# On two of eight cores: convolution gate weights in parts, x rows' residual by tile, shorter steps in the attention's plan

## The chip, the cores and the metric

The kernel runs on the 8 cores of one Trainium2 chip (trn2), one program for all. Each core has five engines: PE (TensorE, matmuls), DVE (VectorE), ACT (ScalarE), POOL (GpSimd) and SP (SyncE), with 16 DMA engines beside them. The metric is device time in microseconds (us) of the slowest core, as the median of several runs.

## What is computed

One decoder layer on x of shape (2, 8192, 1024): a gated feed-forward half step, a mixer, and a second feed-forward half step. The mixer is

```python
proj = h @ w_in
q, k, v, u, b_gate, c_gate, g_attn, g_conv = split(proj)
...  # dilated attention of 3 groups x 4 heads on q, k, v gives o (512 wide)
y_attn = o @ w_attn_branch
conv = conv3(c_gate * u)                    # 3 taps, 1024 channels
y_conv = (b_gate * conv) @ w_conv_branch
merged = sigmoid(g_attn) * y_attn + sigmoid(g_conv) * y_conv
out = merged @ w_out                        # x += gate2 * out
```

## The kernel before

**Who does what.** Each batch of 8192 rows is spread over four cores. Every core owns 1920 rows (15 tiles of 128) and first computes a halo of earlier rows that its attention needs. Cores 0 and 4 have the start of their sequence: they have no halo, and take the first 512 rows as a fifth block beside their own four. The program calls that block XTG (index 4), and its rows the x rows. `either` picks one of two instruction streams by core (`core % 4 == 0` is the stream with x rows, `G.x` in the code), so the two streams have plans of their own. The change is in the plan of cores 0 and 4.

**The plan.** `order_of_work` writes a list of steps; every engine walks the same list and does its part of each step, in that order. Lanes (`spawn`, `tick`) weave side tasks between TensorE steps by a planned clock: after each step a lane says how many planned microseconds must pass before its next one. The `yield 1.6` in `attend` are such numbers. They set an order and nothing at run time.

**Attention.** A head's steps are 8 of `score` and `pv`, then for the x rows `xscore` (scores; ACT exponentiates, POOL masks at L1995) and `xpv` (TensorE; DVE adds the result to its sums). After every third head comes `den`, five divisions by the denominators: a matmul, a logarithm and an exponential on ACT (L1486, L1488), and a product on DVE (L1699).

**Convolution.** For each of 8 chunks `fc` of 128 channels, TensorE makes `cc` and `cu`, DVE multiplies them (`xc`) and applies the three taps (`taps`, L1739 and L1747), TensorE makes `cb`, and DVE multiplies it with the taps' result (L1761; for the x rows L1759, into `stX`, which POOL writes to HBM as `cvs`). `cb` goes round four PSUM banks, so the fifth `cb` waits for the first one's product. The normed x rows lie in `hX`, the upper quarter of buffer C; the x rows' sums `caccX`, products `xcX` and `stX` lie in the quarter below it.

**Gates.** For each block `tb` and each of 8 output chunks `o`, TensorE computes `bgate` for the attention (b = 0, weights `wga`), `branch`, then `bgate` for the convolution (b = 1, weights `wgc`) and its `branch`; ACT takes tanh, DVE combines. `wga` fills the lower half of C and `wgc` the upper half: 2048 KB each as bf16, loaded by POOL (L1937) from f32. `wgc` is loaded whole after the last `cvs`. Behind it in POOL's row stand `wout` (the output weights, L1951, scaled on DVE at L1768 before their use) and the residual rows of block 0.

**Output and second feed-forward.** `wo` multiplies the merged rows by `wout`, DVE adds the residual (L1791). The x rows' residual `x1x` is one load of 2048 KB (L1828), waiting for the last `bgate`, since it lands in the lower half of C. Then come the loads of the first feed-forward weights (L1884). The norms `f` of blocks 1 and 2 send their rows through DMA transposes that SP issues in pairs, the second of a pair waiting for the first (L2035, L2037); DVE scales what arrives (L1564).

Of the kernel before, what the change touches and what calls it, by code (L numbers as in the profile page):

```python
# [16 lines left out]
KC = 8  # L17
# [3 lines left out]
OWN_T = 15  # L21
# [134 lines left out]
class Norm:  # L156
# [3 lines left out]
    def __init__(self, run, tg):  # L160
        self.run, self.tg = run, tg
        self.ss = {"h1": 0, "h2": 1, "o1": 2, "o2": 3, "f": 4}[run]
        li = {"h1": 0, "o1": 0, "h2": 1, "o2": 1, "f": 2}[run]
        self.acol, self.scol = 16 * li, 16 * li + 8
        self.folded = run == "f" and tg < 3
        self.nt = 4 if run[0] == "h" else TILES[tg]


def order_of_work(G):
# [317 lines left out]

    def attend(a):
        yield 1.6
        for s in range(11):  # L490
            if s >= 3:
                P.put("pv", a, s - 3, us=8 * 128 / 2400.0)
            if s < 8:
                P.put("score", a, s, us=8 * 128 / 2400.0)
            yield 1.6
        if G.x:
            for part in range(2 if HEADS[a][0] == 0 else 1):
                P.put("xscore", a, part, us=0.4)
            yield 3.2
            P.put("xpv", a, us=0.5)  # L500
            yield 1.6
        if HEADS[a][0] == GS[-1]:
            for tb in range(G.tbs):
                P.put("den", a, tb, us=MM)
                yield 1.6
# [60 lines left out]
    def conv_b(fc):  # L566
        for tb in range(G.tbs):
            P.put("cb", fc, tb, us=8 * MM)
            P.tick()
        if G.x:  # L570
            P.load("cvs%d" % (fc % 2), "cvs", fc)

    for fc in range(KC):
        conv_uc(fc)
        if fc == 1:
            P.finish(atts[NHEAD - 1])
            P.load("wab", "wab")
            P.load("wcb", "wcb")
        if fc >= 1:
            conv_b(fc - 1)  # L580
            ring_load()
            if fc == 1:
                P.load(*("wga", "wga") if G.x else ("wgc", "wgc"))
    for tb in range(G.tbs):
        P.put("taps", KC - 1, tb)
    conv_b(KC - 1)
    if G.x:
        P.load("wgc", "wgc")
# [20 lines left out]
    for tb in range(G.tbs):  # L609
# [17 lines left out]
        if G.x:  # L627
            if tb in (1, 2):
                P.load("xr%d" % tb, "xr", tb)
            if tb == 3:  # L630
                spawn_f(0)
            if tb == XTG:
                P.load("xx", "x1x")
# [35 lines left out]
def build_nc():  # L669
# [70 lines left out]
    SHARED = {"xx": "h2s1", "cvs0": "h2s2", "cvs1": "h2s3", "xr1": "h2h1", "xr2": "h2h2"}  # L740
# [3 lines left out]
    def programs(G, P):  # L744
# [20 lines left out]
        xX = C[:, 0:8192].bitcast(F32).rearrange("p (n d) -> p n d", n=4)  # L765
        hX2 = C[:, 8192:12288].rearrange("p (k t) -> p k t", k=KC)

        def row_of(run, tg, i):
            if tg == XTG:
                return xX[:, i, :]  # L770
            return xbuf[:, (12 if run in (0, "h1", "h2") and G.x else 4 * tg) + i, :]
# [70 lines left out]
        caccX = C[:, 8192:9216].bitcast(F32)  # L842
        xcX = C[:, 9216:10272].bitcast(F32).rearrange("p (n q) -> p n q", n=16)
        stX = [C[:, 10272 + i * 512:10784 + i * 512] for i in range(2)]
# [135 lines left out]
        taps_to = lambda fc, tb: tap_fc * fc + (tap_fc if tb == XTG else 5 + 3 * tb)  # L980
# [68 lines left out]
        def tensor(pe):  # L1049
# [21 lines left out]
            for kind, key, n in P.steps:  # L1071
# [240 lines left out]
                elif kind == "cb":  # L1312
                    fc, tb = key
                    s = (NHEAD + fc) % 3
                    if tb == 0:
                        pe.wait_ge(DS["ring%d2" % s], at["ring", NHEAD + fc, 2])
# [12 lines left out]
                elif kind in ("bgate", "branch", "wo"):  # L1329
# [11 lines left out]
                    if kind == "bgate":  # L1341
                        tb, o, b = key
                        if tb == 0 and o == 0:
                            pe.wait_ge(DS["wgc" if b else "wga"], 16)
                        if tb == XTG and o == 0 and b == 0:
                            pe.wait_ge(DS["xr1"], 16)
# [28 lines left out]
        def scalar(act):  # L1375
            for kind, key, n in P.steps:
# [124 lines left out]
                elif kind == "bgate":  # L1501
                    tb, o, b = key
                    act.wait_ge(S["bgate"], n)
                    if n > 4:
                        act.wait_ge(S["merge"], (n - 1) // 2 - 1)
                    act.activation(out=tab[2 * (o % 2) + b][:, 0:WIDE[tb]], in_=pss[turn_of[(kind, *key)] % 7][:, 0:WIDE[tb]], func=AF.Tanh,  # L1506
                                   scale=0.5).then_inc(S["tanh"], 1)

        def vector(dve):
# [5 lines left out]
            for kind, key, n in P.steps:  # L1515
# [266 lines left out]
                elif kind == "wo":  # L1782
                    i, hf = key
                    x = row_of(2, i // 4, i % 4)[:, hf * 512:(hf + 1) * 512]
                    if i % 4 == 0 and hf == 0:
                        if i // 4 == XTG:
                            dve.wait_ge(DS["xx"], at["x1x",])
                        else:
                            dve.wait_ge(DS["x%d" % (i // 4)], at["x1", i // 4])
                    dve.wait_ge(S["wo"], n)  # L1790
                    tt(out=x, in0=pss[turn_of[(kind, *key)] % 7][:], in1=x, op=ALU.add).then_inc(S["wadd"], 1)  # L1791

        def gpsimd(pool):
# [6 lines left out]
            for kind, key, n in P.steps:  # L1800
# [24 lines left out]
                elif kind == "x1x":  # L1825
                    pool.wait_ge(DS["xx"], at["xxs",])
                    pool.wait_ge(S["bgate"], total["bgate"])
                    pool.dma_start(out=xX, in_=x1s_d[:, OWN_T:OWN_T + 4, :]).then_inc(DS[n], 16)  # L1828
# [95 lines left out]
                elif kind in ("wga", "wgc"):  # L1924
                    b = kind == "wgc"
                    if G.x and b:
                        for i in range(2):
                            pool.wait_ge(DS["cvs%d" % i], 16 * total["cvs%d" % i])
                    elif G.x:
# [7 lines left out]
                    pool.dma_start(out=wg_all[:, int(b)], in_=kp(win_d[:, 7680 + 1024 * b:8704 + 1024 * b])).then_inc(DS[n], 16)  # L1937
                elif kind == "wab":
# [10 lines left out]
                elif kind == "wout":  # L1949
                    pool.wait_ge(S["tap"], tap_fc * KC)  # L1950
                    pool.dma_start(out=wout, in_=kp(wout_d)).then_inc(DS[n], 16)  # L1951
# [220 lines left out]
```

## Time and profile before

| what | us |
|---|---|
| median of 3 runs | 2279.62 (2278.15 to 2282.47) |
| the profiled execution's own time | 2288.07 |
| its span on the slowest core, core 0 | 2286.5 |
| core 4 in the same execution | 2280.8 |
| the longest of the other six cores, core 7 | 2236.6 |
| PE busy on core 0 | 2039.7 (89% of the span) |

All rows below are of core 0. A row of a timeline gives the start, the duration, the engine, the line, the operation with its tiles, how many instructions are merged, and in brackets how long the engine was idle before and what ended that. PE shows the pipelined matmuls, PEld the loading of weights into the array. L1051 is a helper's line, shared by all matmuls, so matmuls are told apart by their tiles and sizes.

### The profile page before, as it was taken

What the parts mean: (1) busy time and instruction counts of PE and PEld (TensorE: products, weight loads), DVE (VectorE), ACT (ScalarE), POOL (GpSimd) and SP (SyncE); (2) the same over time, 40 slices, a digit from 0 to 9 for tenths busy, and PEclk for the clock granted to TensorE, in tenths of its full rate; (3) what the DMA queues carried; (4) which work ended last, traced back from release to release, by engine and by line L of the source; (5) the groups of instructions that cost most, each with busy time, mean ns of one, the idle gap of its engine ahead of it and who ended that gap; (6) DMA issues with size and microseconds to landing.
All of it is one profiled execution on the core that took longest, in us unless ns stands there. A gap on an engine that the chain in (4) does not pass through costs nothing.

```text
span 2286.5 us, 32628 instructions; the slowest of 8 cores (2218.4 to 2286.5 us)
## 1 busy us (share of the span) xinstructions
PE 2039.7 (89%) x10625; PEld 980.1 (43%) x10792; DVE 998.1 (44%) x1809; ACT 559.4 (24%) x985; POOL 493.3 (22%) x614
## 2 busy tenths in 40 slices
PE   2376689999999998989989995999977999999998
PEld 1132234444444454545444442445433444444444
DVE  1032344444445554545456662433334444544443
ACT  2002121111113676766731111111221111111110
POOL 3123212011103454646541100000141111101000
PEclk8687799999999999999999997999998999999999
DMA  9977646445506843343327315011152412414012
GB/s 169 214 97 115 102 87 95 65 58 82 92 1 161 121 52 45 50 50 46 42 32 117 33 22 113 1 56 56 47 111 53 56 26 33 63 17 56 1 74 103
DMA packets 244491, 160.60 MB, mean 70 GB/s; under 512 B 161632, under 2 KB 225248, under 8 KB 242528
## 3 DMA queue, kind: packets, MB, share of 16 engines
q0 software_dynamic: 145984, 122.71, 34.1%
q1 hardware_dynamic: 98336, 35.71, 7.7%
q8 instruction: 96, 1.57, 0.3%
q14 instruction: 75, 0.61, 0.1%
HBM read 202.69 MB, written 22.02 MB: 98 GB/s over the span
## 4 chain that ended last, share of the span: by engine, by line
PE 81%; DMA 9%; issue 3%; POOL 2%; DVE 2%; ACT 2%; SPq 1%; ACTq 0%; DVEq 0%; POOLq 0%
PE ps L1051 81%; DMA Dw<-ffn_w_gate 2%; DMA C<-w_ada 2%; DMA B<-B 2%; DMA C<-w_in 1%; DMA x1s<-A 1%; POOL Dw L1884 0%; DMA B<-C 0%; ACT C L1418 0%; POOL C L1967 0%; ACT Dw L1459 0%; DMA A<-xh 0%; DVE Dw L1581 0%; ACT A L1486 0%; POOL C L1995 0%
## 5 line engine op out<-in xcount | busy, mean ns | idle before, releaser
L1051 PE MATMUL ps<-B,Dw 128*128 128x512 bf16 (+2 forms) x5085 | 1121.7, 374 | 112.3 <-DMA Dw<-ffn_w_gate 59.1
L1051 PEld LDWEIGHTS ps<-B,Dw 128*128 128x128 bf16 x5152 | 502.3, 99 | 656.3 <-issue 162.1
L1051 PE MATMUL ps<-Dw,E 128*128 128x512 bf16 x1637 | 382.4, 386 | 28.9 <-DVE Dw L1581 21.4
L1570 DVE TENSOR_TENSOR E<-ps,E 128x512 bf16<-128x512 f32 (+1 forms) x220 | 146.1, 665 | 599.9 <-PE ps L1051 566.0
L1440 ACT ACTIVATE E<-ps 128x512 f32<-128x512 f32 (+1 forms) x220 | 126.3, 575 | 1055.9 <-PE ps L1051 1052.0
L1575 DVE TENSOR_TENSOR A<-ps,A 128x512 f32<-128x512 f32 x408 | 275.6, 689 | 70.7 <-PE ps L1051 70.0
L1051 PEld LDWEIGHTS ps<-Dw,E 128*128 128x128 bf16 x1672 | 162.7, 99 | 238.7 <-issue 59.1
L1051 PE MATMUL ps<-C,Dw 128*128 128x512 bf16 x800 | 185.8, 381 | 8.6 <-DVE A L1761 7.0
L1051 PE MATMUL ps<-B,C 128*128 128x512 bf16 (+1 forms) x629 | 146.3, 373 | 20.2 <-DMA C<-w_in 19.6
L1884 POOL DMA_DIRECT2D Dw<-ffn_w_gate x60 | 42.4, 707 | 470.5 <-PE ps L1051 469.6
L1051 PEld LDWEIGHTS ps<-C,Dw 128*128 128x128 bf16 x832 | 80.1, 98 | 95.8 <-issue 8.7
L1774 DVE SCALAR_TENSOR_TENSOR Dw<-Dw,ps 128x512 f32<-128x512 f32 (+1 forms) x80 | 52.8, 661 | 140.2 <-PE ps L1051 136.3
L1506 ACT ACTIVATE Dw<-ps 128x512 f32<-128x512 f32 (+1 forms) x80 | 46.1, 576 | 239.7 <-PE ps L1051 223.6
L1051 PEld LDWEIGHTS ps<-B,C 128*128 128x128 bf16 x640 | 63.2, 99 | 90.9 <-issue 23.6
L1600 DVE CAST Dw<-ps 128x480 bf16<-128x480 f32 (+3 forms) x76 | 40.8, 555 | 125.8 <-PE ps L1051 125.8
L1449 ACT ACTIVATE Dw<-ps 128x480 bf16<-128x480 f32 (+1 forms) x120 | 69.2, 576 | 88.0 <-PE ps L1051 87.8
L1974 POOL TENSOR_TENSOR Dw<-Dw,E 128x512 bf16<-128x512 bf16 x64 | 74.0, 1157 | 69.3 <-ACT Dw L1469 68.9
L1051 PE MATMUL ps<-A,Dw 128*128 128x512 bf16 (+1 forms) x377 | 88.4, 369 | 0.4
L1459 ACT ACTIVATE Dw<-ps,cols 128x480 f32<-128x480 f32 (+1 forms) x120 | 79.6, 664 | 22.4 <-PE ps L1051 22.1
L1462 ACT ACTIVATE Dw<-Dw 128x480 f32<-128x480 f32 (+1 forms) x120 | 73.1, 609 | 11.0
L1051 PE MATMUL ps<-E,Dw 128*128 128x512 bf16 x297 | 68.7, 379 | 0.4
L1051 PEld LDWEIGHTS ps<-Dw,A 128*128 128x128 bf16 x768 | 54.3, 98 | 28.9 <-issue 4.5
(149 smaller groups left out, 1393.3 us busy)
## 6 DMA issues: line engine op xcount, KB each, us to landing
Dw<-w_in POOLq DMA_DIRECT2D x60, 256.0 KB, 6.2
Dw<-ffn_w_down POOLq DMA_DIRECT2D x58, 256.0 KB, 5.4
C<-w_ada POOLq DMA_DIRECT2D x24, 512.0 KB, 7.4
Dw<-ffn_w_gate POOLq DMA_DIRECT2D x48, 256.0 KB, 5.1
Dw<-ffn_w_up POOLq DMA_DIRECT2D x48, 256.0 KB, 5.5
x1s<-A POOLq DMA_DIRECT2D x4, 2048.0 KB, 8.1
out<-A SPq DMA_DIRECT2D x15, 512.0 KB, 2.6
A<-xo POOLq DMA_DIRECT2D x3, 2048.0 KB, 43.5
```

Source lines behind the costliest of these rows:

```text
L1051: return pe.matmul(out, lhsT=lhsT, rhs=rhs, start=first, stop=final)
L1440: act.activation(out=sgb[b][:, 0:w], in_=pss[b][:, 0:w], func=AF.Silu).then_inc(S["silu"], 1)
L1449: act.activation(out=sqb[(n - 1) % 2][:, 0:nc_], in_=pss[1 + (n - 1) % 3][:, 0:nc_], func=AF.Square).then_inc(S["square"], 1)
L1459: act.activation(out=r, in_=pss[4][:, 0:nc_], func=AF.Ln, scale=(1.0 if what == "q" else 1.0 / 128), bias=(cols[:, 57:58] if what == "q" e ...
L1462: act.activation(out=r, in_=r, func=AF.Exp, scale=-0.5).then_inc(S["rr"], 1)
L1506: act.activation(out=tab[2 * (o % 2) + b][:, 0:WIDE[tb]], in_=pss[turn_of[(kind, *key)] % 7][:, 0:WIDE[tb]], func=AF.Tanh, scale=0.5).then ...
L1570: tt(out=hid[u.hb][:, j, 0:u.n], in0=pss[2 + j % 2][:, 0:u.n], in1=sgb[j % 2][:, 0:u.n], op=ALU.mult).then_inc(S["hid"], 1)
L1575: tt(out=x, in0=pss[down_bank(u, n)][:], in1=x, op=ALU.add).then_inc(S["xadd"], 1)
L1600: dve.tensor_copy(out=dst, in_=shape(pss[0][:, 0:nc_])).then_inc(S["vcopy"], 1)
L1774: stt(out=t_, in0=t_, scalar=1.0, in1=pss[turn_of[(kind, *key)] % 7][:, 0:WIDE[tb]], op0=ALU.add, op1=ALU.mult).then_inc(S["gated"], 1)
L1884: pool.dma_start(out=W[u.s][:, 2 * q:2 * q + 2, 0:u.nj * 128], in_=kp(w[q * 256:(q + 1) * 256, c])).then_inc(DS[n], 16)
L1974: pool.tensor_tensor(out=pt, in0=pt, in1=MT[HEADS[a][0]], op=ALU.mult).then_inc(S["masked"], 1)
```

## The change

All of it is for cores 0 and 4.

- The attention's plan has 1.3 for 1.6 between steps, and 4.0 for 3.2 between `xscore` and `xpv`.
- In the last convolution chunk the x block comes first, in `taps` and in `cb` (`conv_order`), and its `cvs` is issued right after its `cb`.
- `wgc` is split. Its first half (rows 0 to 511 of w_in) is loaded right behind `wga`; the second half, which lands on `hX`, comes in four parts `wk` of 256 columns, the first waiting for the x block's last `cb`. Each `bgate` with an even `o` waits for its part.
- To free the place for the first half, `caccX`, `xcX` and `stX` move to buffers E and Dw. `wout` waits in addition for the x block's last product, and two tanh of the first gates wait for the `cvs` writes and for the last products.
- The residual of the x rows comes as four loads of one tile. Tile 0 goes to a free row of A and waits for the last `branch` of block 3; tiles 1 to 3 wait for the last `bgate`, as before.

```diff
+
+
+def conv_order(G, fc):
+    return (XTG, 0, 1, 2, 3) if G.x and fc == KC - 1 else range(G.tbs)
...
+    gap = 1.3 if G.x else 1.6
+
     def attend(a):
-        yield 1.6
+        yield gap
...
-            yield 1.6
+            yield gap
         if G.x:
             for part in range(2 if HEADS[a][0] == 0 else 1):
                 P.put("xscore", a, part, us=0.4)
-            yield 3.2
+            yield 4.0
             P.put("xpv", a, us=0.5)
-            yield 1.6
+            yield gap
...
             for tb in range(G.tbs):
                 P.put("den", a, tb, us=MM)
-                yield 1.6
+                yield gap
...
     def conv_b(fc):
-        for tb in range(G.tbs):
+        for tb in conv_order(G, fc):
             P.put("cb", fc, tb, us=8 * MM)
+            if tb == XTG:
+                P.load("cvs%d" % (fc % 2), "cvs", fc)
             P.tick()
-        if G.x:
-            P.load("cvs%d" % (fc % 2), "cvs", fc)
...
             if fc == 1:
-                P.load(*("wga", "wga") if G.x else ("wgc", "wgc"))
-    for tb in range(G.tbs):
+                if G.x:
+                    P.load("wga", "wga")
+                P.load("wgc", "wgc")
+    for tb in conv_order(G, KC - 1):
         P.put("taps", KC - 1, tb)
     conv_b(KC - 1)
     if G.x:
-        P.load("wgc", "wgc")
+        for i in range(4):
+            P.load("wk%d" % i, "wk", i)
...
                 spawn_f(0)
+                P.load("xx", "x1x", 0)
             if tb == XTG:
-                P.load("xx", "x1x")
+                for i, buf in ((1, "xy"), (2, "xr1"), (3, "xr2")):
+                    P.load(buf, "x1x", i)
...
-        xX = C[:, 0:8192].bitcast(F32).rearrange("p (n d) -> p n d", n=4)
+        xX = C[:, 0:6144].bitcast(F32).rearrange("p (n d) -> p n d", n=3)
         hX2 = C[:, 8192:12288].rearrange("p (k t) -> p k t", k=KC)
 
         def row_of(run, tg, i):
             if tg == XTG:
-                return xX[:, i, :]
+                return xX[:, i - 1, :] if i else xbuf[:, 15, :]
...
-        caccX = C[:, 8192:9216].bitcast(F32)
-        xcX = C[:, 9216:10272].bitcast(F32).rearrange("p (n q) -> p n q", n=16)
-        stX = [C[:, 10272 + i * 512:10784 + i * 512] for i in range(2)]
+        caccX = E[:, 6688:7712].bitcast(F32)
+        xcX = Dw[:, 10240:11296].bitcast(F32).rearrange("p (n q) -> p n q", n=16)
+        stX = [Dw[:, 9216 + i * 512:9728 + i * 512] for i in range(2)]
...
-        taps_to = lambda fc, tb: tap_fc * fc + (tap_fc if tb == XTG else 5 + 3 * tb)
+
+        def taps_to(fc, tb):
+            x_first = G.x and fc == KC - 1
+            if tb == XTG:
+                return tap_fc * fc + (5 if x_first else tap_fc)
+            return tap_fc * fc + (5 if x_first else 0) + 5 + 3 * tb
...
@@ -1342,6 +1360,8 @@
                         tb, o, b = key
                         if tb == 0 and o == 0:
                             pe.wait_ge(DS["wgc" if b else "wga"], 16)
+                        if G.x and tb == 0 and b and o % 2 == 0:
+                            pe.wait_ge(DS["wk%d" % (o // 2)], 16 + 16)
...
+                    elif G.x and n == 2:
+                        for i in range(2):
+                            act.wait_ge(DS["cvs%d" % i], 16 * total["cvs%d" % i])
+                    elif G.x and n == 3:
+                        act.wait_ge(S["cv"], total["cb"])
...
                     if i % 4 == 0 and hf == 0:
-                        if i // 4 == XTG:
-                            dve.wait_ge(DS["xx"], at["x1x",])
-                        else:
+                        if i // 4 < XTG:
                             dve.wait_ge(DS["x%d" % (i // 4)], at["x1", i // 4])
+                    if i // 4 == XTG and hf == 0:
+                        dve.wait_ge(DS[("xx", "xy", "xr1", "xr2")[i % 4]], at["x1x", i % 4])
...
                 elif kind == "x1x":
+                    i, = key
                     pool.wait_ge(DS["xx"], at["xxs",])
-                    pool.wait_ge(S["bgate"], total["bgate"])
-                    pool.dma_start(out=xX, in_=x1s_d[:, OWN_T:OWN_T + 4, :]).then_inc(DS[n], 16)
+                    if i == 0:
+                        pool.wait_ge(S["branch"], at["branch", 3, KC - 1, 1])
+                    else:
+                        pool.wait_ge(S["bgate"], total["bgate"])
+                    pool.dma_start(out=row_of(2, XTG, i), in_=x1s_d[:, OWN_T + i, :]).then_inc(DS[n], 16)
...
                     if G.x and b:
-                        for i in range(2):
-                            pool.wait_ge(DS["cvs%d" % i], 16 * total["cvs%d" % i])
-                    elif G.x:
+                        pool.wait_ge(DS["h2h0"], 16)
+                        pool.dma_start(out=wg_all[:, 1, 0:4], in_=kp(win_d[0:512, 8704:9728])).then_inc(DS[n], 16)
+                        continue
+                    if G.x:
                         pool.wait_ge(S["cv"], at["cb", 0, 3])
                         pool.wait_ge(S["oT"], total["den"])
...
+                elif kind == "wk":
+                    i, = key
+                    c = 8704 + 256 * i
+                    if i == 0:
+                        pool.wait_ge(S["cb"], at["cb", KC - 1, XTG])
+                    pool.dma_start(out=wg_all[:, 1, 4:8, 256 * i:256 * i + 256], in_=kp(win_d[512:1024, c:c + 256])).then_inc(DS[n], 16)
...
                 elif kind == "wout":
                     pool.wait_ge(S["tap"], tap_fc * KC)
+                    if G.x:
+                        pool.wait_ge(S["cv"], at["cb", KC - 1, XTG])
                     pool.dma_start(out=wout, in_=kp(wout_d)).then_inc(DS[n], 16)
```

On POOL, the end of the convolution and the start of the gates, before; the names are those above, `C<-w_in` is `wgc`, `E<-w_out` is `wout`:

```order
L1832 DMA cvs<-C 128x512
L1923 DMA Dw<-w_in 128x8x128 x3
L1832 DMA cvs<-C 128x512 x3
L1937 DMA C<-w_in 128x8x1024
L1951 DMA E<-w_out 128x8x1024
L1847 DMA A<-x1s 128x4096 x2
```

after:

```order
L1861 DMA cvs<-Dw 128x512
L1952 DMA Dw<-w_in 128x8x128 x3
L1861 DMA cvs<-Dw 128x512 x3
L1973 DMA C<-w_in 128x4x256 x4
L1989 DMA E<-w_out 128x8x1024
L1876 DMA A<-x1s 128x4096 x2
```

The last three `cvs` stand in front in both; one load of eight row blocks becomes four loads of four row blocks and 256 columns.

On TensorE, head 8 of the attention, before: the first `C,A` is `xscore`, the second `xpv`, `B,Dw` a projection, `ones_s` sums (from Dw) and denominators (from A and C):

```order
L1051 MATMUL ps<-C,A 128x128 x7
L1051 MATMUL ps<-B,Dw 128x480 x8
L1051 MATMUL ps<-Dw,ones_s 128x512
L1051 MATMUL ps<-B,Dw 128x480 x8
L1051 MATMUL ps<-C,A 128x128 x7
L1051 MATMUL ps<-B,Dw 128x480 x8
L1051 MATMUL ps<-Dw,ones_s 128x480
L1051 MATMUL ps<-A,ones_s 128x512 x3
L1051 MATMUL ps<-A,ones_s 128x384
L1051 MATMUL ps<-C,ones_s 128x512
```

after:

```order
L1069 MATMUL ps<-C,A 128x128 x7
L1069 MATMUL ps<-B,Dw 128x480 x8
L1069 MATMUL ps<-Dw,ones_s 128x512
L1069 MATMUL ps<-B,Dw 128x480 x16
L1069 MATMUL ps<-Dw,ones_s 128x480
L1069 MATMUL ps<-C,A 128x128 x7
L1069 MATMUL ps<-A,ones_s 128x512 x3
L1069 MATMUL ps<-A,ones_s 128x384
L1069 MATMUL ps<-C,ones_s 128x512
```

`xpv` moves behind the next projection and its sum, and stands directly before the denominators.

On TensorE, the last head, from its `xscore` (first `C,A`) to the first `cb` (`B,Dw` of 512), before:

```order
L1051 MATMUL ps<-C,A 128x128 x7
L1051 MATMUL ps<-B,Dw 128x480 x16
L1051 MATMUL ps<-C,A 128x128 x7
L1051 MATMUL ps<-C,Dw 128x512 x8
L1051 MATMUL ps<-A,ones_s 128x512
L1051 MATMUL ps<-C,Dw 128x512 x8
L1051 MATMUL ps<-A,ones_s 128x512
L1051 MATMUL ps<-h2t,Dw 128x2 x16
L1051 MATMUL ps<-A,ones_s 128x512
L1051 MATMUL ps<-A,ones_s 128x384
L1051 MATMUL ps<-C,ones_s 128x512
L1051 MATMUL ps<-B,Dw 128x512 x24
```

after:

```order
L1069 MATMUL ps<-C,A 128x128 x7
L1069 MATMUL ps<-B,Dw 128x480 x8
L1069 MATMUL ps<-C,Dw 128x512 x16
L1069 MATMUL ps<-C,A 128x128 x7
L1069 MATMUL ps<-h2t,Dw 128x2 x16
L1069 MATMUL ps<-A,ones_s 128x512 x3
L1069 MATMUL ps<-A,ones_s 128x384
L1069 MATMUL ps<-C,ones_s 128x512
L1069 MATMUL ps<-B,Dw 128x512 x24
```

The two denominators that stood among the convolution's matmuls move to the others, all five in a row after `xpv`.

## Rows read from the trace of the kernel before

**Rows 1.** The cores: span and mean granted TensorE clock of each
```profile
core 0: 2286.5 us, clock 0.947
...
core 4: 2280.8 us, clock 0.948
...
core 7: 2236.6 us, clock 0.993
```

**Rows 2.** Timeline of TensorE: start us, duration us, what, [idle before <-releaser]
```profile
1378.63 3.19 PE L1051 MATMUL ps<-C,Dw 128*128 128x512 bf16 x7 [7.02 <-DVE A L1761]
...
1404.94 3.57 PE L1051 MATMUL ps<-B,C 128*128 128x512 bf16 x8 [19.63 <-DMA C<-w_in]
...
1411.28 1.89 PE L1051 MATMUL ps<-B,C 128*128 128x512 bf16 x8
```

**Rows 3.** Busy us of PE, PEld, DVE, ACT, POOL; PEclk; DMA share; GB/s
```profile
1404.00:1408.00 4.00, 3.06 (x8) 1.17 (x9) 0.00 (x0) 0.00 (x0) 0.00 (x0) 0.50 1.12 211
```

**Rows 4.** Timeline of VectorE, same place
```profile
1365.91 0.58 DVE L1739 TENSOR_SCALAR A<-E,cw_s 128x720 f32<-128x720 f32 x1
...
1377.42 2.34 DVE L1761 TENSOR_TENSOR A<-ps,A 128x512 bf16<-128x512 f32 x4
1381.99 0.69 DVE L1759 TENSOR_TENSOR C<-ps,C 128x512 bf16<-128x512 f32 x1 [2.23 <-PE ps L1051]
```

**Rows 5.** Timeline of GpSimd, same place
```profile
1383.22 0.54 POOL L1832 DMA_DIRECT2D cvs<-C  x1 [16.09 <-DVE C L1759]
1386.83 0.90 POOL L1937 DMA_DIRECT2D C<-w_in  x1 [3.06 <-DMA cvs<-C]
```

**Rows 6.** DMA issues, 1360 to 1440 us: count, KB, us to landing
```profile
C<-w_in POOLq DMA_DIRECT2D x1, 2048.0 KB, 18.0
E<-w_out POOLq DMA_DIRECT2D x1, 2048.0 KB, 27.3
```

**Rows 7.** Instructions of L1923, loads of 256 KB from w_in
```profile
DMA to landing us min/median/max: 4.4/6.2/15.4
```

**Rows 8.** Timeline of VectorE: the first scaling of the output weights
```profile
1431.08 0.69 DVE L1768 TENSOR_TENSOR E<-E,gtrows 128x1024 bf16<-128x1024 bf16 x1
```

**Rows 9.** Waits of TensorE, 770 to 1210 us: us, times, longest
```profile
PE ps L1051 <- POOL C L1995: 3.9, 6, 1.1
```

**Rows 10.** Timeline of all engines, 1076 to 1096 us
```profile
1083.85 0.55 PE L1051 MATMUL ps<-C,A 128*128 128x128 bf16 x7 [1.07 <-POOL C L1995]
...
1084.51 0.69 DVE L1683 TENSOR_TENSOR C<-ps,C 128x512 f32<-128x512 f32 x1 [0.65 <-PE ps L1051]
...
1087.90 0.58 ACT L1486 ACTIVATE A<-ps 128x512 f32<-128x512 f32 x1
```

**Rows 11.** Timeline of all engines, 1176 to 1232 us
```profile
1197.29 0.59 ACT L1486 ACTIVATE A<-ps 128x512 f32<-128x512 f32 x1
...
1203.95 9.33 PE L1051 MATMUL ps<-B,Dw 128*128 128x512 bf16 x31 [2.04 <-ACT A L1486]
```

**Rows 12.** Waits of TensorE, 1675 to 1745 us
```profile
PE ps L1051 <- DVE C L1791: 16.2, 1, 16.2
```

**Rows 13.** Timeline of GpSimd, 1590 to 1760 us
```profile
1675.45 0.60 POOL L1828 DMA_DIRECT2D C<-x1s  x1 [33.64 <-PE ps L1051]
1677.20 0.73 POOL L1884 DMA_DIRECT2D Dw<-ffn_w_gate  x1 [1.15 <-PE ps L1051]
```

**Rows 14.** Timeline of SyncE's queue, same stretch: DMA transposes
```profile
1687.89 1.19 SPq L2035 DMA_TRANSPOSE B<-B  x1
1697.16 1.19 SPq L2037 DMA_TRANSPOSE B<-B  x1
...
1704.46 1.19 SPq L2037 DMA_TRANSPOSE B<-B  x1
...
1708.27 1.19 SPq L2037 DMA_TRANSPOSE B<-B  x1
```

**Rows 15.** DMA issues, 1560 to 1760 us
```profile
C<-x1s POOLq DMA_DIRECT2D x1, 2048.0 KB, 10.1
```

## What the change will do, written before it ran

> **What bounds the kernel now.** I read the view of the cores first. Cores 0 and 4 take 2286.5 and 2280.8 us, the longest of the others 2236.6 [rows 1]. So a gain on cores 0 and 4 alone reaches the metric until some 50 us are gone, and no other core limits this change. TensorE is busy for 89% of core 0's span, so time can only come from its idle stretches and from stretches at the lower clock; I looked for these in the timeline and the waits of TensorE.
>
> The largest stretch that the change touches stands between convolution and gates. TensorE waits 7.02 us for a VectorE product, does the x block's last `cb`, the first attention gate and its branch, and then idles 19.63 us, until 1404.94, for `wgc` [rows 2]. The granted clock is then 0.50, which is the 1.2 GHz level of the two, 1.2 and 2.4 GHz [rows 3]: sixteen matmuls from 1404.94 to 1411.28 take 6.34 us, where eight at full speed take 1.89 at most [rows 2]. Smaller losses: six waits of TensorE in the attention for the mask of the x rows' scores [rows 9], and 16.2 us in front of the second feed-forward, where VectorE stands at the norms' scaling until DMA transposes land, with the last residual sums queued behind it [rows 12].
>
> **Part 1: the gate weights.** Why is `wgc` late? VectorE starts the last chunk's taps at 1365.91 and gets to the first product of `cb` at 1377.42 [rows 4]. The x block's `cb` comes fifth, so it waits for that product's bank and starts at 1378.63 [rows 2]. Its own product, 0.69 us from 1381.99 [rows 4], ends at 1382.68, `cvs` is issued at 1383.22, and `wgc` at 1386.83, after waiting 3.06 us for `cvs` to land [rows 5]. It takes 18.0 us [rows 6].
>
> After the change all five groups of taps still stand ahead of the first product on VectorE, the x block's merely first. So the 7 us wait stays, now before block 3's `cb`: the same bank, the same 1378.6. What moves is POOL. The x block's product is now the first, ends at 1377.42 + 0.69 = 1378.1, and `cvs` follows 0.54 later, as before, and takes 0.54: `wk` 0 is issued at 1379.2, since `hX` has long been read. Nothing but `cvs` is ahead of it. Parts of 256 KB from the same matrix land 4.4 us after issue at best, 6.2 in the median and 15.4 at worst [rows 7]; they come in threes, so the first of a batch lies near the minimum, and I take 5.0: `wk` 0 is there at 1384.2. TensorE wants it when the first gate and branch are done, 1404.94 - 19.63 = 1385.3 before, and some 0.4 sooner now, as the `cb` done at the lower clock has 384 columns for 512: 1384.9. So I count no wait; the median would leave 0.5. Parts 1 to 3 are wanted two output chunks apart each, 56 matmuls or 12 us, and are ahead of that. The first half of `wgc` is issued behind `wga` in the second chunk, six chunks early, and behind the load of the next chunk's weights, so it delays none that is near.
>
> The gain: start at 1384.9 for 1404.94, **20.0 us**. Because TensorE goes on without idling, the sixteen matmuls run at full clock: 6.34 - 2 x 1.8 = **2.8 us**. Bounds: at worst, with `wk` 0 taking 15.4, it lands at 1394.6, TensorE waits 9.7 us and restarts at the lower clock, which leaves 10.3; at best 22.8. I take 22.8.
>
> The added waits: two tanh on ScalarE wait for `cvs` (issued 1378.7) and for the last products, all done by about 1382, before the gates they belong to; nothing. `wout` is issued some 5 us earlier than before, with 1 MB ahead of it and not 2.
>
> **Part 2: the attention.** Despite its name, the order of steps shows only one thing for heads 0 to 10: `xpv` comes one projection later. The smaller gap moves nothing there, since each step already comes at the next projection. Six waits for the mask, 3.9 us in all, the longest 1.1 [rows 9], lie in front of `xpv`; the projection that is put ahead of it is eight matmuls of 480 columns, 1.8 us, longer than any of them. So **3.9 us** go. In the three heads with denominators the square, logarithm and exponential of that projection stand on ScalarE ahead of the denominators' first logarithm at 1087.90 [rows 10]; they now start up to 1.6 us sooner, of which 1.07 is the wait already counted, and the new wait of the denominators on VectorE's sum (0.69 us, [rows 10]) takes some back: between 0 and 0.5 a head, I take **1.0 us** for three. The last head loses: its denominators ran from 1197.29, two of them under the convolution's matmuls, and the first `cb` started at 1203.95 [rows 11]. Now five stand in a row behind `xpv`. By an estimate from the same timeline in the new order, TensorE reaches `xpv` at 1197.5, VectorE has the sum at 1199.2 behind the x taps, the first logarithm starts at 1199.7, and at about 1.2 us for each logarithm and exponential the fifth logarithm ends at 1205.2: **1.3 us lost**. Sum 3.6 us gained; bounds 5.4 gained (no loss in the last head, all 1.5) and 1.4 lost (the waits reappear as waits for the sum).
>
> **Part 3: the x rows' residual.** The 2048 KB are not late themselves; they share the DMA engines. They took 10.1 us [rows 15], the feed-forward weights queue behind them, and the first transpose, at 1687.89, needs until 1697.16, the second tile until 1704.46, while later ones come 3.8 us apart [rows 14]. A quarter now moves to block 3's end, where the transposes have 40 us to spare: the queue is empty 10.1 / 4 = 2.5 us earlier. Two more issues on POOL at 0.60 us are hidden by its 1.15 us wait for the last branch [rows 13]; if not, they cost 1.2. The transposes already under way at 1688 stay slow, so not all of it arrives at TensorE: I take **1.8 us**, bounds 2.5 gained and 1.2 lost.
>
> The Trainium skill, "DMA: Bandwidth & Descriptors", section Anatomy of one DMA, gives a DMA 2.0 us plus its bytes at 436 GB/s. By that the load would take an estimated 6.8 us, not the 10.1 of the row, a quarter of its moving part 1.2 us and this term 0.9; the sum would come out 0.9 us higher. The row decides.
>
> **Sum.** 22.8 + 3.6 + 1.8 = 28.2 us. The profiled execution is 2286.5 us of span and 1.6 around it, 2288.07; it lies 8.4 above the median 2279.62 that it stands for. The change moves waits that both have, so 28.2 is taken off both: span of core 0 about 2258, median **2251.4**.
>
> **Rivals.**
>
> *The parts come together.* If the four `wk` share the engines and land as one, `wk` 0 is there after half of `wgc`'s 18.0 us, at 1388.2. TensorE waits 3.3 us and restarts at 1.2 GHz: 16.7 in place of 22.8, time 2257.5; at the worst landing of [rows 7] 2263.9. For it: nothing in the rows shows parts of this shape alone. Against it: the best landing of 4.4.
>
> *The later `xpv` costs.* If the denominators' wait for VectorE's sum eats the 3.9 us and the last head loses more, part 2 is 3 us on the other side: 2258.0. For it: the sum of the x rows now stands directly before its use.
>
> *Slower: the output weights come late.* VectorE's first scaling of `wout` stands in its row 26 us after TensorE takes up the gates (1431.08 [rows 8]); that place now comes at about 1408, and a scaling that waits holds the gates' products behind it, so PSUM runs full. Before, `wout` landed 27.3 us after its issue, behind 2 MB [rows 6]; now it is issued at about 1382.8, so 1410 by that, 1401 with the megabyte less. Each microsecond after 1408 costs one. It turns the result only from 1408 + 28 = 1436, 53 us after issue, twice the row; at 60 us it would give 2286.
>
> *It doesn't do what it says.* The shorter gap does nothing, as the order shows; that is in the forecast.
>
> **How the numbers follow.** Forecast 0.72, parts together 0.16, `xpv` costs 0.07, `wout` late 0.03, and 0.02 for a mixture that ends within 0.2% (4.6 us, about what a measurement of this kernel can tell from no change). Faster is the first three: 0.95; same 0.02; slower 0.03. The range: all best ends give 30.7 us, 2248.9, and the runs before spread by 4, so 2247; upward it takes in the first rival's worst landing, 2264. That holds the forecast and the first two rivals.
>
> **What would show it.** Right: TensorE's wait for `C<-w_in` gone or under 1 us; the first `wk` issued 1.1 us after the x block's product and landing within 6 us; clock 1.00 through the first gates; no wait for `POOL C` masks in the attention; the wait in front of the second feed-forward down from 16.2 us to about 14.5 [rows 12]; cores 0 and 4 still the longest. Wrong: a new TensorE wait for `C<-w_in` of some microseconds (parts together), a VectorE wait for `w_out` ahead of its scaling (the slower rival), or waits for VectorE's x sums in front of the denominators. A saving at 1385 that comes back at 1700 would make the forecast wrong in a way that I hold for unlikely, since nothing there runs to a fixed time.

## The result, and the profile after

| | before | after |
|---|---|---|
| median of 4 runs, us | 2280.51 (2278.15 to 2282.47) | 2255.51 (2253.73 to 2258.83) |
| ratio | | 0.9892, 95% interval 0.9875 to 0.9910 |
| the profiled execution, us | 2288.07 | 2253.89 |

The change takes off 25.0 us, between 20.5 and 28.5 by the interval; 28.2 were forecast: from the 2279.62 of the three runs then known to 2251.4 us, in a range from 2247 to 2264. The two profiled executions are 34.2 us apart, since the one of before lies 7.6 above its median and the one of after 1.6 below. So I compare stretches of the two traces, between the same matmuls of TensorE, and not the spans. On core 0 (core 4 in brackets), in us:

| stretch of TensorE | before | after | difference | predicted |
|---|---|---|---|---|
| to the last `down` of the first feed-forward | 726.03 (724.92) | 720.68 (721.25) | -5.35 (-3.67) | 0 |
| from there to the first `cb`, the attention | 477.92 (477.07) | 473.12 (472.85) | -4.8 (-4.2) | -3.6 |
| from chunk 6's x-block `cb` to the third gate | 48.04 (45.99) | 26.84 (25.17) | -21.2 (-20.8) | -22.8 |
| wait in front of the second feed-forward | 16.2 (15.5) | 14.8 (14.5) | -1.4 (-1.0) | -1.8 |

The first row lies ahead of everything that the change touches. The changed kernel had 720.68 there in this execution and 728.85 in another, so that row is the spread between executions. The other three give 27.4 on core 0 and 26.0 on core 4.

The cores of after, to be set beside [rows 1]:
```profile
core 0: 2252.3 us, clock 0.957
...
core 2: 2236.2 us, clock 0.989
...
core 4: 2251.4 us, clock 0.956
```
Cores 0 and 4 still set the time, now by some 15 us over the others, not 45.

TensorE of core 0 at the gates (start, duration, what, idle before), to be set beside [rows 2]:
```profile
1368.35 2.72 PE L1069 MATMUL ps<-B,Dw 128*128 128x384 bf16 x8 [6.45 <-DVE Dw L1784]
...
1376.49 1.89 PE L1069 MATMUL ps<-B,C 128*128 128x512 bf16 x8 [1.63 <-DMA C<-w_in]
...
1379.94 1.89 PE L1069 MATMUL ps<-B,C 128*128 128x512 bf16 x8
```
The wait of some 7 us for the x block's product stands as said, 6.45 us, now in front of the last `cb`. The wait for the weights is down from 19.63 to 1.63 us, and the eight matmuls behind it take 1.89 us, not 3.57. The granted clock there, from the stretches' view as in [rows 3], is at its upper level:
```profile
1376.00:1378.00 2.00, 1.51 (x8) 0.71 (x8) 0.69 (x1) 0.00 (x0) 0.00 (x0) 1.00 1.37 195
```

GpSimd at the same place, as in [rows 5]:
```profile
1368.74 0.54 POOL L1861 DMA_DIRECT2D cvs<-Dw  x1 [11.75 <-DVE Dw L1784]
1369.27 3.02 POOL L1973 DMA_DIRECT2D C<-w_in  x4
1372.25 0.93 POOL L1989 DMA_DIRECT2D E<-w_out  x1
```
`cvs` and the four parts go out one behind the other, the parts without `cvs` having to land. The parts' time from issue to landing, core 0 and then core 4:
```profile
DMA to landing us min/median/max: 7.1/8.0/8.9
...
DMA to landing us min/median/max: 4.6/6.3/7.2
```
The landing of the first part was assumed at 5.0 us. It took 4.6 on core 4, where TensorE did not wait, and 7.1 on core 0, where it did.

The output weights, on which the slower rival rested: landing after issue, as in [rows 6], and VectorE's first scaling, as in [rows 8]:
```profile
E<-w_out POOLq DMA_DIRECT2D x1, 2048.0 KB, 18.4
```
```profile
1399.74 0.69 DVE L1793 TENSOR_TENSOR E<-E,gtrows 128x1024 bf16<-128x1024 bf16 x1
```
They were there at 1372.25 + 18.4 = 1390.7, nine microseconds ahead of their use.

Waits of TensorE in the attention, core 0, as in [rows 9] (us, times, longest):
```profile
PE ps L1069 <- ACT A L1506: 14.4, 16, 1.9
PE ps L1069 <- DVE C L1708: 3.7, 4, 0.9
```
The line of the masks is gone. On core 0, waits for VectorE's sums in front of the denominators have come, 3.7 us in four, and those for ScalarE's logarithms are down to 14.4 us from 18.7; on core 4 the sums are 0.7 and the logarithms 18.3, from 18.1.

### The profile page after: what moved, and what is told of

It reads as the page before. It is cut to its first block, busy times and chain, and to the rows that moved or that the text cites. A ratio compares the mean times of both kernels' runs of the same rounds, so it can differ in the third digit from the quotient of the medians.

```text
span 2252.3 us, 32819 instructions; the slowest of 8 cores (2226.9 to 2252.3 us)
## 1 busy us (share of the span) xinstructions
PE 2046.6 (91%) x10792; PEld 981.2 (44%) x10792; DVE 999.3 (44%) x1809; ACT 559.4 (25%) x985; POOL 498.7 (22%) x621
## 4 chain that ended last, share of the span: by engine, by line
PE 84%; DMA 7%; DVE 2%; issue 2%; POOL 1%; ACT 1%; SPq 1%; DVEq 0%; ACTq 0%; POOLq 0%
PE ps L1069 84%; DMA Dw<-ffn_w_gate 2%; DMA C<-w_ada 2%; DMA B<-B 1%; POOL Dw L1913 1%; DMA B<-C 0%; ACT A L1506 0%; DMA A<-xh 0%; SPq L2077 0%; DVE Dw L1606 0%; SPq L2075 0%; DMA C<-w_in 0%; POOL C L2005 0%; DVE A L1772 0%; DMA Dw<-ffn_w_down 0%
## 5 line engine op out<-in xcount | busy, mean ns | idle before, releaser
L1069 PE MATMUL ps<-Dw,E 128*128 128x512 bf16 x1672 | 387.5, 387 | 25.8 <-DVE Dw L1606 21.4
L1600 DVE TENSOR_TENSOR A<-ps,A 128x512 f32<-128x512 f32 x420 | 283.8, 689 | 73.8 <-PE ps L1069 72.8
```

Of the source, the lines that this page charges most:

```text
L1069: return pe.matmul(out, lhsT=lhsT, rhs=rhs, start=first, stop=final)
L1600: tt(out=x, in0=pss[down_bank(u, n)][:], in1=x, op=ALU.add).then_inc(S["xadd"], 1)
```

## The experiments

Each is measured against the kernel before, run in the same session; a hundredth of the ratio is 22.8 us.

**The three parts, each alone.** First the diff ahead cut to the gates, with all that goes with the split of `wgc` (the x block first, the moved buffers, the added waits):

```diff
-    for tb in range(G.tbs):
+    for tb in conv_order(G, KC - 1):
         P.put("taps", KC - 1, tb)
     conv_b(KC - 1)
     if G.x:
-        P.load("wgc", "wgc")
+        for i in range(4):
+            P.load("wk%d" % i, "wk", i)
```

> Only the gate weights' part of the change: wgc in two halves with the second in four parts, the x block first in the last chunk, and the moved buffers; attention and residual as before. My theory, from the two traces: the stretch from the last convolution chunk to the third gate group is 21 us shorter (wait for C<-w_in from 19.6 to about 1.6 us, and sixteen matmuls back at full clock, 2.9 us); nothing else moves, so the median is about 2259.5, 21 below before. Rival: later stages give part of it back, because the residual and feed-forward loads then meet other work; then the wait in front of the second feed-forward grows beyond 16.2 us and the whole run gains under 17.

Ratio 0.9915 (0.9893 to 0.9937), 19.4 us. On core 0 the first part lands after 4.8 us, and TensorE does not wait for `C<-w_in`:
```profile
DMA to landing us min/median/max: 4.8/5.9/6.9
```
The stretch to the third gate is 24.97 us on core 0 and 24.92 on core 4. So the forecast's mechanism and nearly its size stand alone; some 2 us hang on how fast one DMA is in an execution.

Then the two numbers of the attention's plan:

```diff
-            yield 3.2
+            yield 4.0
             P.put("xpv", a, us=0.5)
-            yield 1.6
+            yield gap
```

> Only the attention's numbers (1.3 and 4.0) of the change. My theory: xpv one projection later takes the six mask waits (3.9 us) and about 1.9 us of ScalarE's waits in front of the denominators, and the last head loses 1.0: from the end of the first feed-forward to the first cb the stretch is 4 to 5 us shorter, median about 2276. Rival: the denominators' new wait for VectorE's x sums and the last head eat it, and the stretch changes by less than 1 us.

Ratio 0.9975 (0.9965 to 0.9985), 5.7 us; on core 0 the attention takes 473.66 us, 4.3 less. The masks' waits are gone, and the wait for the gate weights is 19.4 us, as before. TensorE's waits in the attention:
```profile
PE ps L1053 <- ACT A L1488: 18.7, 16, 2.2
...
PE ps L1053 <- DVE C L1685: 0.7, 1, 0.7
```

And the residual by tile:

```diff
-                P.load("xx", "x1x")
+                for i, buf in ((1, "xy"), (2, "xr1"), (3, "xr2")):
+                    P.load(buf, "x1x", i)
```

> Only the x rows' residual by tile. My theory: the first transposes of the norms in front of the second feed-forward finish 1 to 2 us sooner, since 512 KB less are in the DMA engines ahead of the feed-forward weights; TensorE's wait there falls from 16.2 to about 14.8 us, median about 2279, within the noise. Rival: the 1.4 us seen there belong to the other parts, and the wait stays at 16.2.

Ratio 0.9994 (0.9984 to 1.0004): no difference that shows, though a gain of the forecast 1.8 us would still lie in the interval. The wait in front of the second feed-forward is 15.7 us on core 0 and 14.8 on core 4; in the kernel with the attention alone, which has the old residual, it is 14.8 and 15.3. Over both cores of the three profiles without this part it is 15.3 us on average (14.5 to 16.2), over those of six with it, whose taps come as in the changed kernel or as before, 14.8 (13.7 to 15.7); in the two kernels below with alternating blocks it is 13.4 to 13.7, and no run says why. The three parts add up: 0.85 + 0.25 + 0.06 is 1.16%, for 1.08 of the whole change.

**The x block last again,** in the changed kernel:

```diff
 def conv_order(G, fc):
-    return (XTG, 0, 1, 2, 3) if G.x and fc == KC - 1 else range(G.tbs)
+    return range(G.tbs)
```

> The changed kernel with the x block last again in the last chunk (taps and cb in the old order); wgc still in halves and parts. My theory: cvs is then issued about 5 us later after TensorE takes up work, the four parts behind it, and the first part lands about 7 us after its issue: TensorE waits 6 to 8 us for C<-w_in in place of 1.6 and restarts at the lower clock, so 7 to 10 us of the 21 go and the median is about 2264. Rival: if the early first half does it all, the order of the x block matters by under 2 us.

Ratio 0.9902 (0.9887 to 0.9917), which the intervals can't tell from the whole change. The trace can. TensorE of core 0:
```profile
1374.02 3.19 PE L1069 MATMUL ps<-C,Dw 128*128 128x512 bf16 x7 [7.01 <-DVE A L1786]
...
1385.62 3.57 PE L1069 MATMUL ps<-B,C 128*128 128x512 bf16 x8 [5.54 <-DMA C<-w_in]
```
The first part goes out at 1379.15, 5.1 us after that `cb` starts; in the changed kernel it is 0.9 after the last `cb`'s start. The wait is 5.5 us on core 0 and 3.2 on core 4, and on core 0 the clock is lost again: 33.22 us to the third gate for 26.84. The order of blocks is worth 6.4 us there; on core 4, where the clock stayed up, it is 28.64 us for 25.17, 3.5 more. That is less than the 7 to 10 expected, and more than the 2 of the rival.

**The parts ahead of the last store, and the blocks alternating.** Three kernels, beside the changed kernel in the same session. In the second, taps and `cb` of the last chunk alternate by block; the third also gives the last two heads the old 3.2. The steps that come earlier are taken out of their old places:

```diff
     def conv_b(fc):
         for tb in conv_order(G, fc):
+            if G.x and fc == KC - 1:  # in the second and third
+                P.put("taps", fc, tb)
             P.put("cb", fc, tb, us=8 * MM)
             if tb == XTG:
+                if fc == KC - 1:  # in all three
+                    for i in range(4):
+                        P.load("wk%d" % i, "wk", i)
                 P.load("cvs%d" % (fc % 2), "cvs", fc)
...
-            yield 4.0
+            yield 4.0 if a < 10 else 3.2  # in the third
```

> The changed kernel itself, on the same chip as the three runs that vary it, so that they can be set against it: a ratio to the kernel before of 0.989, as measured first (0.9875 to 0.991). In its trace the 6.4 us in which TensorE waits for VectorE's products of the x block in the last convolution chunk, and a wait of 0.5 to 2.5 us for the weights of the first second-half gate.

Ratio 0.9886 (0.9870 to 0.9903). On core 0 the wait for the product is 6.45 us again, and the one for the weights nearly the same:
```profile
1386.55 1.89 PE L1069 MATMUL ps<-B,C 128*128 128x512 bf16 x8 [1.77 <-DMA C<-w_in]
```

> The four parts of the second gate half are issued ahead of the last store of the x block's convolution rows. In the changed kernel's trace the store went out at 1368.74 and the first part at 1369.27, 1.1 us after VectorE's product that the store waits for; the x block's last convolution group was over some 10 us earlier. Theory A (the wait of 1.6 us for that part is the store's doing: POOL is a queue, and the part stands behind it): the first part goes out up to 10 us earlier, the wait is gone, 1.6 us less than the changed kernel, and no clock is lost there. Theory B (the part is slow because other transfers run beside it): it goes out earlier, but the store and the write of other rows run beside it all the same; it takes 8 to 10 us and ends within 1 us of where it ended, no gain.

GpSimd, core 0:
```profile
1357.73 3.12 POOL L1972 DMA_DIRECT2D C<-w_in  x4 [0.30 <-issue]
1369.20 0.56 POOL L1860 DMA_DIRECT2D cvs<-Dw  x1 [8.35 <-DVE Dw L1783]
```
The parts leave 11 us ahead of the store, land from 5.7 us on, and no wait for them is left: 25.03 us to the third gate, 1.8 less than the changed kernel in its own session. Theory A holds on core 0; on core 4 there was no such wait to lose. The ratio, 0.9905 (0.9883 to 0.9927), does not show it: cores 2 and 3, which this doesn't touch, were the longest in several of these executions.

> As the kernel with the parts ahead of the store, and the last chunk's taps and convolution groups alternate by block, so that VectorE can form the x block's product behind that block's own five groups of taps and TensorE goes on with block 0's taps meanwhile. Theory A (the 6.4 us in front of the taps of the changed kernel is a wait for a PSUM bank that VectorE frees only after its row of products; with the blocks alternating the products come along as the taps do): the wait falls below 1.5 us, the clock stays at its full rate over it, 6 to 9 us less than the changed kernel. Theory B (VectorE is the bound in this chunk, its products of five blocks take what they take): the wait moves to the convolution groups behind the taps, in pieces, and the gain is below 3 us.

Ratio 0.9855 (0.9833 to 0.9877), some 7 us better than the changed kernel. TensorE, core 0:
```profile
1361.22 6.64 PE L1071 MATMUL ps<-B,Dw 128*128 128x512 bf16 x32
1367.70 1.89 PE L1071 MATMUL ps<-B,C 128*128 128x512 bf16 x8
...
1373.75 1.89 PE L1071 MATMUL ps<-B,C 128*128 128x512 bf16 x8
```
No wait and no lower clock are left between the last `cb` of four blocks and the gates, on either core: 15.98 us to the third gate, 9.05 less than with the parts ahead of the store alone. That is theory A. (Its text puts the wait in front of the taps, which are VectorE's; TensorE's rows show it in front of the last `cb`.) By the traces of core 0 the gain over the changed kernel is 10.9 us, by the ratios some 7, uncertain by 6. The 7 us wait that the forecast left where it was had been for the taking.

> As the kernel with alternating blocks, and the last two heads keep the 3.2 of the kernel before between their scores and value products of the x rows. The changed kernel's last head was 1.0 us longer in its trace on core 0 and 2.5 us on core 4, where 4.0 pushed its steps apart with no other head to stand between them. Theory A: 1.0 to 2.5 us less than the kernel with alternating blocks. Theory B (that loss is the end of ScalarE's row of exponentials, whatever the order): within 0.5 us of it.

Ratio 0.9845 (0.9809 to 0.9881), the lowest of all, some 2245 us on the median of before, though its interval takes in the second kernel's ratio. The last denominators on core 0:
```profile
1189.31 0.38 PE L1071 MATMUL ps<-A,ones_s 128*128 128x512 bf16 x1
...
1194.84 8.73 PE L1071 MATMUL ps<-B,Dw 128*128 128x512 bf16 x32 [1.83 <-ACT A L1508]
```
From the last 480-column matmul that waits for VectorE in the attention to the first `cb` it is 24.69 us on both cores, as in the kernel before; the changed kernel has 27.32 and 27.73, so the tail was 2.6 and 3.0 us longer there, not the 1.0 and 2.5 of the expectation. Over the whole attention the saving against the second kernel is 2.7 us on core 0 and 0.4 on core 4; the average of both is 1.4 below that of four profiles with 4.0 throughout. That lies in theory A's range, but the cores differ by more than the theories, so its size stays open. Now the other cores, up to 2243.6 us in this profile, are within some 5 us of cores 0 and 4: more of the same would soon reach nobody.

**What the transposes wait for.** Two kernels on the residual term. In the first, the three parts of the x rows' residual that come late fetch 16 columns of 1024. In the second, the down weights of the second feed-forward are loaded behind the norms and not ahead of the transposes:

```diff
     def head3(load):
         load(0, 0)
-        load(0, 1)
+        if not G.x:
+            load(0, 1)
         if G.x:
             spawn_f(1)
...
             spawn_f(XTG)
+            load(0, 1)
```

> The changed kernel, whose three later parts of the x rows' residual (512 KB each, issued when the last gate is done) fetch 16 of their 1024 columns: 1.5 MB less in front of the second feed-forward. It leaves most of the x rows' residual out. Theory A (the first transposes wait until the loads ahead of them have passed; in the changed kernel's trace the loads moved 437 GB/s while the residual ran and 205 while the weights ran, so 1.5 MB is worth 3.6 us at the first rate, and 7.6 us by the 10.1 us that 2 MB took to land before): the second transpose, 9.9 us behind the first in the changed kernel, comes 4 to 6 us behind it, and the wait of 14.8 us in front of the second feed-forward falls to 7 to 11. Theory B (the feed-forward weights alone hold the transposes): the wait stays above 13.5 us, and the quarter that the change moved away, 0.5 MB, was worth nothing.

SyncE's transposes and the wait of TensorE on core 0 (the changed kernel had the first two transposes at 1656.53 and 1666.47):
```profile
1657.92 1.19 SPq L2074 DMA_TRANSPOSE B<-B  x1
1667.52 1.19 SPq L2076 DMA_TRANSPOSE B<-B  x1
```
```profile
PE ps L1069 <- DVE C L1816: 15.2, 1, 15.2
```
1.5 MB fewer, and the second transpose comes 9.6 us behind the first for 9.9; on core 4 it is 10.2 for 10.0, and the wait there 14.3 us for 14.5. Theory A falls. What the DMA engines moved, in 40 slices of 0.625 us, first in this kernel from 1645, then in the changed kernel from 1644 us; the weight loads are issued from 1647.23 and from 1645.86:
```profile
GB/s 0 0 7 16 16 11 52 151 203 203 200 118 184 174 164 175 188 197 197 205 203 206 207 203 211 215 211 203 210 205 205 204 202 148 27 1 0 8 198 3
```
```profile
GB/s 0 0 144 210 374 420 419 387 400 264 215 195 223 195 205 200 208 198 210 205 206 198 208 203 220 205 209 191 220 189 219 199 208 211 178 49 16 20 189 28
```
The weights run at some 205 GB/s until the 34th or 35th slice in both. The residual filled the slices ahead of them, which stand nearly empty without it. The weights behind it do land sooner without it: the gate weights 7.1 us after their issue for 8.5 (medians of four), and the down weights, here and then in the changed kernel, so:
```profile
Dw<-ffn_w_down POOLq DMA_DIRECT2D x4, 256.0 KB, 11.6
```
```profile
Dw<-ffn_w_down POOLq DMA_DIRECT2D x4, 256.0 KB, 13.4
```
But this does not reach the transposes: the second comes 20.3 us after the first weight load's issue for 20.6, and on core 4 20.9 for 20.7. In the kernel before, with the whole residual ahead, it is 20.0 and 20.1.

> The changed kernel, whose four loads of down weights (256 KB each) come behind the norms of block 3 in place of ahead of the transposes. At 205 GB/s, the rate while weights ran in the changed kernel's trace, they are 5.1 us of the row ahead of the second transpose. Theory A (as above, every load ahead counts by its time): the wait of 14.8 us falls to 9.5 to 11, the next wait (4.7 us for VectorE) stays, and the kernel is 3 to 5 us faster. Theory B: the transposes, one every 1.3 to 2.5 us in SyncE's row when nothing else moves, are the bound, eight of them in a row 15 us; the wait falls by 2 us at most.

Ratio 0.9892 (0.9856 to 0.9928): nothing gained. SyncE and the waits, core 0:
```profile
1652.70 1.19 SPq L2079 DMA_TRANSPOSE B<-B  x1
1660.44 1.19 SPq L2081 DMA_TRANSPOSE B<-B  x1
...
1671.28 1.25 SPq L2079 DMA_TRANSPOSE B<-B  x1
1677.49 1.19 SPq L2081 DMA_TRANSPOSE B<-B  x1
```
```profile
PE ps L1075 <- DVE C L1822: 13.9, 1, 13.9
...
PE ps L1075 <- DVE Dw L1612: 3.5, 1, 3.5
```
The second transpose comes 7.7 us behind the first, 2.2 less than in the changed kernel, but the eighth is now 6.2 us behind the seventh, beside the loads issued at 1666.60, and `down` waits 3.5 us for scaled weights. By its number theory B holds, though not for its reason: transposes are slow beside the weight loads, and where four of these move, later transposes are slow.

**One load for the four parts:**

```diff
-        for i in range(4):
-            P.load("wk%d" % i, "wk", i)
+        P.load("wk0", "wk", 0)        # all 1024 columns
```

> The changed kernel with its second half of the attention-free gate weights as one load of 1024 KB in place of four of 256 KB. Theory A (what counts is the earlier start and that half is already there; the four parts share the engines and land nearly together, the first 7.1 us after its issue and the last 2 to 4 us later): the wait of 1.6 us becomes 4 to 6 us, and eight to sixteen matmuls run at the lower clock, 4 to 7 us more in all. Theory B (a part that is issued first is served first, and the whole half takes four times as long): the load takes 12 us or more, the wait is over 8 us.

Ratio 0.9914 (0.9886 to 0.9942). Core 0, landing and TensorE:
```profile
DMA to landing us min/median/max: 8.7/8.7/8.7
```
```profile
1381.75 1.89 PE L1068 MATMUL ps<-B,C 128*128 128x512 bf16 x8 [3.20 <-DMA C<-w_in]
```
1 MB lands after 8.7 us, where the first of four parts takes 7.1 and the last 8.9 at most. The wait is 3.2 us on core 0 and 3.3 on core 4, a little below what theory A gave, and only core 4 restarts at the lower clock. To the third gate it is 28.41 us on core 0, 1.6 more than in the changed kernel, and 31.35 on core 4, 6.2 more. So the four parts are worth 1.6 to 6.2 of the 21 us; the rest is the earlier issue and the half that is there already. No run takes this half alone away; what shows of it is the landing of 8.7 us for the 18.0 of the whole.

## Why the prediction held, and where its terms were off

- **The wait for the gate weights** was seen rightly: its chain (taps, product, `cvs`, landing of `cvs`, 18.0 us of load), what stays of it (the 7 us wait, now for the x block's product), and that `wk` 0 is held by `cvs` alone. Mis-sized was one number, "I take 5.0" for the first landing: in six profiles of kernels with this order of issue it was 4.5 to 5.2 us in eight cases of twelve, and 6.3 to 7.5 in the other four, three on core 0 and one on core 4. Of 22.8 us 21.2 came on core 0 and 20.8 on core 4, which had less to lose (19.10 us of wait before); alone, 19.4 by the ratio.
- **The clock** came as said: TensorE idled 1.63 us, and the granted clock behind it was 1.00. (Its "6.34 - 2 x 1.8" is 2.74, not 2.8.)
- **The parts coming together** was a rival worth 6.1 us. In the profile of the changed kernel the parts come close to that on core 0 (7.1 to 8.9 us), and not on core 4 (4.6 to 7.2). The kernel with one load is that rival in the flesh: half of 18.0 us was put at 9.0 and a wait of 3.3, 8.7 and 3.2 were measured, and the price is 6.2 us on the core that lost its clock and 1.6 on the other.
- **The attention**: the masks' 3.9 us went as said. Net 4.2 to 4.8 us came for 3.6, and 5.7 by the ratio of the part alone; single executions vary by some 4 us, and over both cores of the nine profiles with 4.0 throughout the stretch is 473.4 us, over those of the three with the old numbers 477.1, so 3.7. That the net is so near is partly luck, since two terms are off in opposite directions. "1.3 us lost" in the last head was too little: its tail is 2.6 to 3.0 longer, half a microsecond of it eight matmuls that used to stand ahead of it. The heads before it gave some 6.5 for 4.9, that half microsecond included. Beyond the masks, TensorE's waits there fell by 1.8 us on core 0 and not at all on core 4; where the rest of the 6.5 comes from, no run says.
- **The residual** is the term whose mechanism failed, at its last step, "not all of it arrives at TensorE: I take 1.8 us". The 1.4 us in the table above are what executions differ by. With nearly all of the later three quarters gone, the weight loads behind them do land 1.3 to 1.8 us sooner on core 0 (by "the queue is empty 10.1 / 4 = 2.5 us earlier" three quarters would give 7.6). But the second transpose comes only 0.3 us sooner there, and the wait is no shorter. What the transposes do respond to is how many weight loads run beside them (7.7 us in the pair with eight, 9.9 with twelve); why they don't gain from the earlier landing stays open. The two more issues on GpSimd were hidden as said: the first weight load goes out 1.76 us after the residual for 1.75. The sentence on the Trainium skill ("DMA: Bandwidth & Descriptors", Anatomy of one DMA) made the term 0.9 us; the runs speak for neither figure. On the rate, 436 GB/s there, the trace agrees for the residual, up to 420 in the row above; the loads of weights behind it, which turn f32 into bf16, reach half of that; no run tells that conversion from other reasons.
- **The slower rival** was far off: the output weights had 9 us to spare.

## What to carry to other kernels

A load that stands at the end of a chain of waits is best taken apart by what each piece of its target waits for: half of this one needed nothing that was late, and that and the earlier issue made 15 to 19 of the 21 us, the finer parts the rest. When a wait for VectorE is found behind a row of its work, ask whether TensorE's own row can be cut to go along with it, before taking the wait as given. A transfer that lands sooner shortens the kernel only if the engine that idles was waiting for it: follow a saving link by link to that wait, and take the bytes away once before counting them.

## What the runs showed that was not expected

- The same 256 KB part, issued in the same surroundings, lands after 7.1 us on core 0 and 4.6 on core 4 in one execution of the changed kernel, and after 7.1 and 4.8 in another. It is not a matter of the core: with the gates alone core 0 has 4.8, and in the kernel with the thin residual, which does not differ here, core 0 has 5.2 and core 4 7.5, with a wait of 2.1 us. No run says why.
- Waits of nearly one length left two clocks: after 3.20 us eight matmuls took 1.89 us on core 0, after 3.25 us 3.57 on core 4, in one execution of the kernel with one load. (With the x block last, a wait of 3.23 us on core 4 left 1.89.) The granted clock of the two, core 0 first:
```profile
1381.75:1383.45 1.70, 1.70 (x8) 0.78 (x9) 0.00 (x0) 0.00 (x0) 0.00 (x0) 1.00 1.12 212
...
1378.80:1382.20 3.40, 3.38 (x9) 1.17 (x10) 0.00 (x0) 0.00 (x0) 0.00 (x0) 0.50 1.13 213
```
